# Inputs laid out by numpy in place of turns on TensorE, at the opening of a two-block decoder kernel

## The edit

The host lays out x and mem transposed (`x_t`, `mem_t`), all parameter vectors as one matrix of columns (`params`), the spatial matrices transposed (`ws_t`) and the six slabs of queries and keys with 8 KB contiguous per partition (`qk_laid`). The kernel loads these in place of turning them on TensorE. On the sync queue the halves of `x_t` go in turn with the halves of the first slab, and X, still loaded by rows for the squares and the residual, goes ahead of the second slab. ScalarE squares X after it has split the second slab, and two slabs of VectorE's low parts change places with the root and the scaling of sine and cosine. `mem_t` is loaded by ScalarE's queue after the squares of mem.

```diff
-        stage = at("stage", [128, 4, 128], ph + 72 * KB)
+        xT = at("xT", [128, 8, 256], b0 - 8 * KB)
+        mT = at("mT", [128, 8, 256], ph + 60 * KB)
-        add_wstat("qk", w_in, 0, 1536)
+        for i in range(6):
+            put_slab("qk", qk_laid[i].rearrange("p (c n) -> p c n", c=8), 8, 256)
 # TensorE, open_rows
-                turn_x(0)
-                turn_x(1)
-                e.transpose(o[:, 0:16], stage[0:16, 0, :], cb[0:16, 0:16]).then_inc(S.prm_turn, 1)
-                for k in range(2, 8):
-                    turn_x(k)
 # TensorE, queries_and_keys
-                    if unit == 9:
-                        for i in range(4):
-                            mm = e.transpose(o[:, i * 128:(i + 1) * 128], stage[:, i, :], ident)
 # TensorE, memory_rows
-                for k in range(4):
-                    turn_m(k)
...
-                for k in range(4, 8):
-                    turn_m(k)
 # TensorE, mixers
-                for h in range(4):
-                    mm = e.transpose(o[:, h * 128:(h + 1) * 128], wsr[:, h, :], ident)
 # ScalarE, open_rows
                 load(cb[:, :], consts[:, 0:256], S.in_cb)
+                load(prm[:, :], params[:, :], S.in_prm)
                 a.wait_ge(S.zero, 1)
-                square_half(X, scr, 0, 0, 0).then_inc(S.sq_x, 1)
-                square_half(X, scr, 0, 0, 1).then_inc(S.sq_x, 1)
-                a.wait_ge(S.in_x1, 16)
-                square_half(X, scr, 0, 1, 0).then_inc(S.sq_x, 1)
+                copy(sm[:, 250:251], sm[:, 251:252])
+                a.wait_ge(S.in_prm, 16)
                 for half in range(2):
+                    a.wait_ge(*((S.in_xt, 16) if half else (S.in_xt_half, 16)))
                     for k in range(4 * half, 4 * half + 4):
-                        a.wait_ge(S.x_turn, k + 1)
-                        split_cols(S.x_hi, nAH[:, k, :], banks[bank["x", k]][:, 0:256], pcol("ln_mix_g", k))
+                        split_cols(S.x_hi, nAH[:, k, :], xT[:, k, :], pcol("ln_mix_g", k))
                     hi_half(half)
-                square_half(X, scr, 0, 1, 1).then_inc(S.sq_x, 1)
                 hi_to(1)
+                a.wait_ge(S.in_x, 16)
+                for tb in range(2):
+                    for h in range(2):
+                        square_half(X, scr, 0, tb, h).then_inc(S.sq_x, 1)
 # ScalarE, queries_and_keys
+                    if unit == 2:
+                        hi_to(2)
+                        factors(0)
                     if unit % 2 == 0:
                         take(slab["qk"][unit // 2])
-                    if unit == 2:
-                        factors(0)
...
+                        if unit == 7:
+                            a.wait_ge(S.sq_x, 8)
+                            load(mT[:, :, :], mem_t[:, :, :], S.in_mem)
 # VectorE, open_rows and queries_and_keys
                     lo_half(half)
+                lo_to(1)
                 newton(0, mean_squares(0, 1024, EPS, S.sq_x, (1, 3), (2, 4)))
                 diagonal(0, 0)
-                lo_to(1)
...
+                    if unit == 2:
+                        lo_to(2)
...
                         for c in (sinT, cosT):
                             scaled(c, c, 0).then_inc(S.trig, 1)
+                        lo_to(3)
 # ScalarE, mixers
-                copy(wsT[0:64, :, :], bv[0:64, :, :]).then_inc(S.ws, 1)
-                copy(wsT[64:128, :, 64:128], bv[64:128, :, 64:128]).then_inc(S.ws, 1)
 # sync
-                    load(dst[:, 0:4, :], src[:, 0:4, :], S.in_half)
-                    load(dst[:, 4:8, :], src[:, 4:8, :], landed[0])
+                    for q, sems in enumerate(((S.in_xt_half, S.in_half), (S.in_xt, landed[0]))):
+                        o = slice(4 * q, 4 * q + 4)
+                        load(xT[:, o, :], x_t[:, o, :], sems[0])
+                        load(dst[:, o, :], src[:, o, :], sems[1])
-            load(X[:, 0, :], xr[:, 0, :], S.in_x0)
-            load(X[:, 1, :], xr[:, 1, :], S.in_x1)
             for n in range(5):
...
+                if n == 1:
+                    load(X[:, :, :], xr, S.in_x)
                 send(n)
-            for dst, src in later_params:
-                load(dst, src, S.in_prm)
```

More of the change, by code:

```diff
@@ L86 @@
 EVENTS = (
-    "in_x0 in_x1 in_cb in_prm0 in_half in_rope in_prm in_mem in_mask in_grow hs in_layer in_rt "
+    "in_x in_xt in_xt_half in_cb in_half in_rope in_prm in_mem in_mask in_grow hs in_layer in_rt "
     "out_main out_over zero ws_zero "
     "hi lo prod step act_step root diag spread R "
-    "x_turn x_hi x_lo prm_turn prm sq_x trig rope_sin rope_cos rot rope_out "
+    "x_turn x_hi x_lo sq_x trig rope_sin rope_cos rot rope_out "
     "va qkb "
@@ L96 @@
     "ur_v ur_a up_g cv_a cv cv_g yf h_hi h_lo us gx sq_g xres "
-    "glu_s glu_a glu_t th taps mrow sq_gm vn ws_turn ws pool py gm yg dw co0 cat_mm cat_hi cat_lo "
+    "glu_s glu_a glu_t th taps mrow sq_gm vn pool py gm yg dw co0 cat_mm cat_hi cat_lo "
     "cln_mm dd csq cln_v cln_diag "
@@ L149, in halves, with program @@
     return (0, 2, 1, 3).index(tb_half) + 1
-def program(nc, x, mem, consts, stacks, w, out, cap):
+def program(nc, x, mem, consts, stacks, laid, w, out, cap):
     ctx = ExitStack()
@@ L160, in at @@
             return nc.alloc_sbuf_tensor_at(name, shape, dt, offset=off)
+        x_t, mem_t, params, ws_t, qk_laid = laid
         arena = nc.sbuf_bytes_remaining() if callable(nc.sbuf_bytes_remaining) else nc.sbuf_bytes_remaining
@@ L235, in program @@
         gmrow = at("gmrow", [128, 384], ph + 21 * KB)
-        wsr = at("wsr", [128, 4, 128], ph + 23 * KB)
         wsT = at("wsT", [128, 4, 128], ph + 25 * KB)
@@ L530, in program @@
         flags, bank = {}, {}
-        later_params = []
         all8 = [(k, k) for k in range(8)]
@@ L626, in open_rows @@
                 t.wait_ge(S.in_cb, 16)
[L627 to L632, removed]
-                turn_x(0)
-                turn_x(1)
-                b = bank["prm", 0] = ring.take()
-                o = claim(b, (S.prm, 1))
-                t.wait_ge(S.in_prm0, 32)
-                e.transpose(o[:, 0:16], stage[0:16, 0, :], cb[0:16, 0:16]).then_inc(S.prm_turn, 1)
-                for k in range(2, 8):
-                    turn_x(k)
             def queries_and_keys():
@@ L675, in queries_and_keys @@
                         rotate(unit - 3)
-                    if unit == 9:
-                        b = bank["prm", 1] = ring.take()
-                        t.wait_ge(S.in_prm, 16 * len(later_params))
-                        o = claim(b, (S.prm, 2))
-                        for i in range(4):
-                            mm = e.transpose(o[:, i * 128:(i + 1) * 128], stage[:, i, :], ident)
-                        mm.then_inc(S.prm_turn, 1)
                 for s, _ in enumerate(v_proj(slab["va"], 512, nAH, nAL, (S.x_lo, 8), lambda tb: (S.va, tb + 1))):
@@ L1013, in mixers @@
                     pass
-                b = bank["ws", l] = ring.take()
-                t.wait_ge(S.in_layer, 96 * (l + 1))
-                o = claim(b, (S.ws, 2 * l + 2))
-                for h in range(4):
-                    mm = e.transpose(o[:, h * 128:(h + 1) * 128], wsr[:, h, :], ident)
-                mm.then_inc(S.ws_turn, 1)
                 ring.go([4, 5, 6, 7, 0, 2, 1, 3])
@@ L1040, in mixers @@
                     b = bank["gm", l, tb] = ring.take()
-                    t.wait_ge(S.ws, 2 * l + 2)
+                    t.wait_ge(S.in_layer, 112 * (l + 1))
                     t.wait_ge(S.ws_zero, 1)
@@ L1535, in open_rows @@
                 load(cb[:, :], consts[:, 0:256], S.in_cb)
+                load(prm[:, :], params[:, :], S.in_prm)
                 a.wait_ge(S.zero, 1)
[L1537 to L1541, removed]
-                square_half(X, scr, 0, 0, 0).then_inc(S.sq_x, 1)
-                square_half(X, scr, 0, 0, 1).then_inc(S.sq_x, 1)
-                a.wait_ge(S.in_x1, 16)
-                square_half(X, scr, 0, 1, 0).then_inc(S.sq_x, 1)
-                a.wait_ge(S.prm_turn, 1)
-                copy(prm[:, 0:16], banks[bank["prm", 0]][:, 0:16]).then_inc(S.prm, 1)
-                a.wait_ge(S.prm, 1)
+                copy(sm[:, 250:251], sm[:, 251:252])
+                a.wait_ge(S.in_prm, 16)
                 for half in range(2):
+                    a.wait_ge(*((S.in_xt, 16) if half else (S.in_xt_half, 16)))
                     for k in range(4 * half, 4 * half + 4):
-                        a.wait_ge(S.x_turn, k + 1)
-                        split_cols(S.x_hi, nAH[:, k, :], banks[bank["x", k]][:, 0:256], pcol("ln_mix_g", k))
+                        split_cols(S.x_hi, nAH[:, k, :], xT[:, k, :], pcol("ln_mix_g", k))
                     hi_half(half)
-                square_half(X, scr, 0, 1, 1).then_inc(S.sq_x, 1)
                 hi_to(1)
+                a.wait_ge(S.in_x, 16)
+                for tb in range(2):
+                    for h in range(2):
+                        square_half(X, scr, 0, tb, h).then_inc(S.sq_x, 1)
```

(72 more changed lines are left out.)

## The computation

```python
n = rms_norm(h, ln_mix_g[l])
proj = n @ w_in[l]
qa, ka, va, qb, kb, vb, ga, gb = jnp.split(proj, splits, axis=-1)
qa = rope(qa.reshape(b, s, A_HEADS, HEAD_DIM), pos)
ka = rope(ka.reshape(b, s, A_HEADS, HEAD_DIM), pos)
...
m = rms_norm(mem, ln_mem_g[l])
h = h + memory_cross_attn(n, m, w_xq[l], w_xkv[l], w_xo[l])
...
ws_m = jnp.where(mask[None], ws, jnp.zeros_like(ws))
z = jnp.einsum('hij,bnjhc->bnihc', ws_m, vb) + b.T[None, None, :, :, None]
```

## Where the time went without the edit

| | before |
|---|---|
| median of three runs | 1763.65 us |
| the profiled execution's own time | 1763.51 us |
| its span | 1761.6 us |
| TensorE busy | 1713.8 us (97%) |
| VectorE busy | 1162.4 us (66%) |
| ScalarE busy | 917.3 us (52%) |
| DMA, mean over the span | 284 GB/s |
| DMA in the last third | 386 to 422 GB/s in most slices |

### One profiled run, no edit

How to read it: one execution, slowest core, us unless ns; L and a number is a source line. 1 busy time by engine, 2 the same in 40 slices (tenths; PEclk the granted TensorE clock), 3 DMA queues, 4 the chain that set the end, 5 groups by cost and what they waited for, 6 DMA issues and landing times.

```text
span 1761.6 us, 25303 instructions
## 1 busy us (share of the span) xinstructions
PE 1713.8 (97%) x10523; PEld 1403.4 (80%) x10523; DVE 1162.4 (66%) x1455; ACT 917.3 (52%) x994; POOL 12.5 (1%) x29
## 2 busy tenths in 40 slices
PE   7999998999999999999999999999999999999997
PEld 7989887899987999998777777776777777676774
DVE  6765576767687655668686666665765766775654
ACT  5445655655556443445475554554464555554542
POOL 0000000000000000001000000000000000000000
PEclk9999999999999999999999999999999999999999
DMA  9534442576556376557658999999999999999995
GB/s 325 161 101 143 144 144 97 175 240 197 172 176 184 122 229 214 168 166 261 253 182 347 382 407 399 421 421 421 386 389 392 422 399 417 420 400 417 418 418 227
DMA packets 158793, 500.20 MB, mean 284 GB/s; under 512 B 9961, under 2 KB 99791, under 8 KB 115407
## 3 DMA queue, kind: packets, MB, share of 16 engines
q1 hardware_dynamic: 152911, 489.04, 73.1%
q10 hardware_dynamic: 4800, 6.50, 1.2%
q0 software_dynamic: 960, 2.96, 0.6%
HBM read 496.82 MB, written 1.65 MB: 283 GB/s over the span
## 4 chain that ended last, share of the span: by engine, by line
PE 83%; DVE 10%; ACT 5%; issue 1%; DMA 0%; DVEq 0%; ACTq 0%
PE bank L574 22%; PE bank L576 21%; PE bank L575 21%; PE bank L1264 9%; DVE splitL L2204 5%; PE bank L1297 4%; ACT splitH L1492 2%; DVE co L2673 2%; PE bank L1243 1%; PE bank L1199 1%; PE bank L603 1%; PE bank L1116 0%; DVE fb L2555 0%; PE bank L1226 0%; PE bank L1234 0%
## 5 line engine op out<-in xcount | busy, mean ns | idle before, releaser
L2204 DVE TENSOR_TENSOR splitL<-raw,splitH 128x2048 fp32r<-128x2048 f32 (+1 forms) x248 | 562.1, 2271 | 197.1 <-ACT splitH L1492 196.0
L1492 ACT ACTIVATE splitH<-raw 128x2048 fp32r<-128x2048 f32 (+2 forms) x250 | 470.5, 1890 | 189.1 <-PE bank L576 110.6
L574 PE MATMUL bank<-RAH,splitH 128*128 128x256 f32 x1088 | 312.2, 287 | 6.2 <-DVE RAL L2214 3.3
L575 PE MATMUL bank<-RAL,splitH 128*128 128x256 f32 x1088 | 308.5, 284 | 0.0
L576 PE MATMUL bank<-RAH,splitL 128*128 128x256 f32 x1088 | 308.4, 283 | 0.0
L574 PE MATMUL bank<-splitH,RBH 128*128 128x512 f32 x736 | 293.3, 398 | 3.0 <-DVE splitL L2204 3.0
L576 PE MATMUL bank<-splitH,RBL 128*128 128x512 f32 x736 | 287.4, 390 | 0.0
L575 PE MATMUL bank<-splitL,RBH 128*128 128x512 f32 x736 | 286.8, 390 | 0.0
L2204 DVE TENSOR_TENSOR splitL<-rawx,splitH 128x2048 fp32r<-128x2048 f32 x89 | 203.7, 2290 | 53.7 <-ACT splitH L1492 53.3
L574 PEld LDWEIGHTS bank<-RAH,splitH 128*128 128x128 f32 x1088 | 209.1, 192 | 10.2 <-DVE RAL L2214 4.5
L1492 ACT ACTIVATE splitH<-rawx 128x2048 fp32r<-128x2048 f32 x89 | 170.3, 1914 | 83.8 <-PE bank L576 66.4
(11 more groups left out here) (342 smaller groups left out, 2066.9 us busy)
## 6 DMA issues: line engine op xcount, KB each, us to landing
raw<-in_moe_wg SPq DMA_DIRECT2D x71, 1024.0 KB, 8.4
raw<-in_moe_wd SPq DMA_DIRECT2D x69, 1024.0 KB, 9.5
raw<-in_moe_wu SPq DMA_DIRECT2D x68, 1024.0 KB, 10.4
rawx<-in_moe_wu SPq DMA_DIRECT2D x44, 1024.0 KB, 9.0
rawx<-in_moe_wd SPq DMA_DIRECT2D x43, 1024.0 KB, 10.6
rawx<-in_moe_wg SPq DMA_DIRECT2D x41, 1024.0 KB, 10.4
raw<-in_w_in SPq DMA_DIRECT2D x24, 1024.0 KB, 7.2
raw<-in_w_up SPq DMA_DIRECT2D x22, 1024.0 KB, 5.1
```

Source lines behind the costliest of these rows:

```text
L574: e.matmul(o, lh, rh, start=start, stop=False)
L575: e.matmul(o, lh, rl, start=False, stop=False)
L1492: return e.activation(o, src, ACT.Copy)
L2204: e.tensor_tensor(l[:, 0:size], raws[home[n]][:, 0:size], h[:, 0:size].bitcast(F), ALU.subtract)\
```

## On the chip

The kernel needs nearly the same time, 0.2% less.

The changed kernel takes 1760.12 us, the median of 10 runs (1758.31 to 1761.64), beside 1763.68 us of the kernel before in its 10 (1761.88 to 1764.83): 3.56 us less, a ratio of 0.998 with a 95% interval of 0.997 to 0.9989. Timed once more it took 1760.09 us against 1763.39 us, a ratio of 0.9985 (0.9975 to 0.9994). The profiled execution took 1758.87 us, 4.64 us less than the profiled one of before; so the pair of traces differs by more than the medians do, and what of it belongs to the change has to be told apart.

What follows compares the result with a forecast made beforehand. TensorE, busy for 97% of the span, was taken as the bound. Gains of 1.74 + 0.44 + 0.44 us, 0.5 us lost and some tenths for banks made about 2.9 us: 1760.8 us, range 1757.3 to 1764.2.

Steps and rivals of the forecast that it cites:

- a change within 0.2%: Whole kernel: the time stays within 0.2% of the kernel before; chance 0.50, beside 0.40 faster and 0.10 slower.
- The turns of mem, 1.74 us: In the chain that ended last: removing 16 turns from TensorE gains 0.87 us for eight, 1.74 us in all.
- Some tenths for scores that no longer wait for banks of mem: At the attention scores: some tenths of a microsecond gained, as they no longer wait for banks of mem.
- The parameters' turns, 0.44 us: In TensorE's stream: removing the four turns of parameters gains 0.44 us.
- Half of 0.88 us for the turns of the spatial matrices: Ahead of conv taps and a wait for ScalarE, both layers: removing these turns gains 0.44 us, half of 0.88.
- A first product at 9 us: At the opening: products begin at 9 us instead of 12.01 us; the 3 us become a wait for the second slab.
- The second slab at 14.8 to 15.8 us, its products from 19 to 20 us, the rotation half a microsecond later: At the opening: slab lands then, unit 2 begins as before, the rotation's wait stays or grows by half a microsecond.

## Review

### Why the prediction was right, and where it missed

The prediction was 1760.8 us, with a range of 1757.3 to 1764.2 us; the measured 1760.12 us lies 0.7 us below it. It held a change within 0.2% to be likeliest, and the measured 3.56 us is just past that bound of 3.53 us; timed once more it was 3.30 us. The main cause of the gain is that the 16 turns of mem (transpositions of 128 x 128 pieces) left TensorE's stream: with these turns alone taken out of the kernel before, it took 1760.1 us, as the whole change did in the same set (1760.09 us, against 1763.39 us before), and with them alone put back into the changed kernel it took 1763.29 us (some 0.8 us of that by a longer wait for a bank, which the kernel before did not have). That the sum came so near the time was in part luck, as two of its terms were too large and the time held something else that it lacked.

- **The turns of mem, 1.74 us.** Right. The two groups gave 0.87 and 0.97 us, and the first scores of attention behind them start 2.09 us earlier. Worth learning: a turn's own duration is 0.27 us, but eight of them hold the stream for 0.87 us, 0.11 us each. The Trainium skill, page "TensorE: Matmul & The Clock Gate", Part 4, gives about 275 ns for one 128 x 128 turn in bf16 in one kernel; the fp32 turns here, 270 to 273 ns each, agree with it as a duration.
- **Some tenths for scores that no longer wait for banks of mem (PSUM banks that hold its turned pieces).** Too large. The terms that the prediction names come to 2.12 us, so its 2.9 us hold about 0.8 us for this. The wait for a bank that went was 0.22 us, part of 0.29 us gained at that place.
- **The parameters' turns, 0.44 us.** Right: 0.54 us between the rotation (the product with `rot`) and the place behind them.
- **Half of 0.88 us for the turns of the spatial matrices.** Wrong, it was nothing. TensorE reaches the next slab of weights earlier and waits for VectorE's low part of it instead, 0.33 us in the first layer and 0.42 us in the second. The chain of before showed VectorE there (its split from 529.97 to 532.17 us, around the turns at 531.82 us), and that should have set the term to zero.
- **A first product at 9 us.** Wrong as a step: it came at 12.05 us, as late as before, since all 512 columns of parameters were awaited and landed at 8.04 us. It changed no sum, because the prediction let the second slab eat these 3 us. With the 16 needed columns loaded first, the first product came at 9.55 us, and the first product of the second slab started at 19.57 instead of 19.62 us, behind a wait of 1.33 us.
- **The second slab at 14.8 to 15.8 us, its products from 19 to 20 us, the rotation half a microsecond later.** Right: 15.33 us, 19.62 us and 0.58 us. The bytes queued ahead of the slab, at the rate of the kernel before, give 15.9 us; the allowance for longer rows, which no run tests by itself, brought it into the range. Of the 0.58 us only 0.20 us are a longer wait of the rotation; 0.27 us were there when the second slab's products began, at 19.62 in place of 19.35 us. With X, which is loaded by rows, put behind the second slab and the 16 columns of the gains loaded first, the slab landed at 12.77 us and the first scores moved up by 1.76 us.
- **What the sum lacked.** The terms that the traces bear out add up to about 2.1 us; the medians fell by 3.3 to 3.56 us. The prediction came close partly because 0.44 us for the spatial turns, which brought nothing, and half a microsecond too much for the banks stood in for the rest. Part of the rest is how the median falls: in the second timing the 19 runs of before lie in two groups, 8 up to 1762.39 us and 11 from 1763.34 us, with the median in the upper one; the means fell by 2.4 us with the turns of mem alone taken out and by 2.7 us with the whole change, but by 3.5 us in the first timing. Behind the first scores the traces of the two kernels differ by stretches at the lower clock of 1.2 GHz, and some of these wander: the kernel before had one at 108 us in one trace and none there in the next, the changed kernel one at 267 us and then one at 488 us instead. One of them cost 1.56 us at 108 us. The Trainium skill, page "TensorE: Matmul & The Clock Gate", Part 1, says of the slow matmuls at the start of a kernel that their number varies from run to run with the phase of the clock gate; the stretches here lie far behind the start, and they too differ between traces of one kernel. Whether the change makes such stretches rarer is not settled: of 44 runs of the kernel before 11 have a mean granted clock of 0.994 or 0.995, of 20 runs of the changed kernel none; but with the turns of mem alone taken out 3 of 10 have 0.995, at the same median as the whole change.

### What to carry to other kernels

Here work taken out of a stream that never pauses was worth its step in the stream (0.11 us a turn), not its duration (0.27 us), and only where the chain runs through that engine: 16 turns of mem ahead of the scores gave nearly all of the gain, eight of the spatial matrices beside VectorE's splits gave none. The transposing itself now falls to numpy on the host, whose time this metric does not hold. When a load is moved ahead at the opening, add up the bytes queued before each slab and look for the slab that becomes late, since an earlier first product only waits for it. For changes of a few microseconds compare milestones in the traces of single stages, look at how the single runs lie as well as at their median, and profile the same kernel twice, before a difference of clock is put down to the change.

### What the runs showed that was not expected

The slow stretches are mostly not tied to a place. Of two traces of the kernel before, one has a granted clock of 0.54 from 108.2 to 111.8 us and the other 1.00, while both have one near 0.5 from 272 to 278 us; of two of the changed kernel, one has 0.66 from 267 to 272 us and the other 1.00 there and 0.52 at 488 us. At the opening of the changed kernel, matmuls go at the slow pace without a lower clock being shown: 0.21 us a step from 12.6 to 15.4 us, 0.12 us later, with a granted clock of 1.00 in both (kernel after, timeline and view by stretch, and the view of a stretch of the kernel before):

```profile
13.04 0.41 PE L577 MATMUL bank<-RAL,splitH 128*128 128x256 f32 x1
13.26 0.41 PE L578 MATMUL bank<-RAH,splitL 128*128 128x256 f32 x1
...
16.22 0.28 PE L576 MATMUL bank<-RAH,splitH 128*128 128x256 f32 x1
16.34 0.28 PE L577 MATMUL bank<-RAL,splitH 128*128 128x256 f32 x1
```

```profile
12.00:15.50 3.50, 3.44 (x16) 3.48 (x17) 2.67 (x5) 1.41 (x3) 0.00 (x0) 1.00 1.01 415
15.50:20.00 4.50, 4.49 (x37) 4.29 (x37) 2.73 (x7) 4.50 (x10) 0.00 (x0) 1.00 1.03 429
...
13.00:16.00 3.00, 3.00 (x16) 3.00 (x16) 3.00 (x17) 2.51 (x4) 0.00 (x0) 0.50 1.10 349
```

In this opening TensorE had done nothing until 12.05 us. In the kernel before the same step of 0.21 us stands from 13 to 16 us beside a granted clock of 0.50, so the 1.00 of the changed kernel may well be a missing record and not the clock; no run shows which.

A small load on another queue can land late as well: 256 KB of parameters, issued on ScalarE's queue at 1.20 us while 3 MB were issued on the sync queue up to 3.6 us, landed at 8.04 us. With the 16 columns of the gains (8 KB) by themselves and issued first, at 0.76 us, ScalarE started at 5.54 us; what of this is the size and what the place in the queue was not told apart.
